# AdaLN weights through a ring of six buffers, and attention scores two steps ahead

**Profiler page.** How to read it: one execution, slowest core, us unless ns; L and a number is a source line. 1 busy time by engine, 2 the same in 40 slices (tenths; PEclk the granted TensorE clock), 3 DMA queues, 4 the chain that set the end, 5 groups by cost and what they waited for, 6 DMA issues and landing times. The chain is left out here.

```text
span 1820.4 us, 29486 instructions
## 1 busy us (share of the span) xinstructions
PE 1670.2 (92%) x11660; PEld 1551.8 (85%) x11660; DVE 967.7 (53%) x1738; ACT 573.2 (31%) x906; POOL 210.3 (12%) x197
## 2 busy tenths in 40 slices
PE   5996997989999999999998757999999999999996
PEld 3993444979999999999898527999999999999996
DVE  1437675787754475445874796323772232232338
ACT  3215565244231222122373214322252212211221
POOL 0000121332350155013000110000000000000000
PEclk8996999989999999999999788999999999999998
DMA  9521663512443344333238975122132222222212
GB/s 302 117 75 65 204 219 97 97 47 70 130 136 96 96 130 136 98 89 109 81 119 241 284 229 180 55 69 70 59 97 76 69 82 72 79 76 64 71 46 58
DMA packets 278176, 204.37 MB, mean 112 GB/s; under 512 B 35704, under 2 KB 243568, under 8 KB 278064
## 3 DMA queue, kind: packets, MB, share of 16 engines
q1 hardware_dynamic: 249024, 166.65, 31.4%
q10 hardware_dynamic: 25040, 29.70, 5.1%
q0 software_dynamic: 4000, 6.43, 1.5%
HBM read 178.10 MB, written 24.64 MB: 111 GB/s over the span
## 5 line engine op out<-in xcount | busy, mean ns | idle before, releaser
L497 PE MATMUL PS<-XH,WH 128*128 128x320 f32 x2112 | 489.0, 313 | 20.2 <-DVE XL L1088 7.7
L497 PE MATMUL PS<-XH,WL 128*128 128x320 f32 x2112 | 485.5, 311 | 0.0
L497 PE MATMUL PS<-XL,WH 128*128 128x320 f32 x2112 | 485.4, 311 | 0.0
L497 PEld LDWEIGHTS PS<-XH,WH 128*128 128x128 f32 x2112 | 357.4, 190 | 21.8 <-issue 10.6
L462 ACT ACTIVATE WH<-RAW 128x1024 fp32r<-128x1024 f32 x188 | 198.4, 1057 | 555.8 <-PE PS L497 555.3
L497 PEld LDWEIGHTS PS<-XL,WH 128*128 128x128 f32 x2112 | 357.7, 190 | 0.0
L497 PEld LDWEIGHTS PS<-XH,WL 128*128 128x128 f32 x2112 | 356.9, 190 | 0.0
L720 DVE TENSOR_TENSOR HT<-PS,GT 128x640 f32<-128x640 f32 x52 | 42.8, 824 | 421.5 <-PE PS L497 419.4
L467 DVE TENSOR_TENSOR WL<-RAW,WH 128x1024 fp32r<-128x1024 f32 x188 | 242.1, 1313 | 3.8 <-ACT WH L462 2.8
L497 PE MATMUL PS<-HH,WH 128*128 128x320 f32 x832 | 190.5, 310 | 0.0
L497 PE MATMUL PS<-HH,WL 128*128 128x320 f32 x832 | 189.7, 309 | 0.0
(11 more groups left out here) (258 smaller groups left out, 1722.5 us busy)
## 6 DMA issues: line engine op xcount, KB each, us to landing
RAW<-in_ffn_w SPq DMA_DIRECT2D x120, 512.0 KB
RAW<-in_w_ada SPq DMA_DIRECT2D x72, 512.0 KB
c_scratch<-G ACTq DMA_DIRECT2D x32, 256.0 KB, 3.5
b_scratch<-BP ACTq DMA_DIRECT2D x16, 512.0 KB, 2.6
RAW<-in_ssm_w_glu SPq DMA_DIRECT2D x16, 512.0 KB
CPL<-c_scratch SPq DMA_DIRECT2D x8, 1024.0 KB, 5.1
ADA<-in_w_ada SPq DMA_DIRECT2D x12, 512.0 KB
RAW<-in_ffn_w SPq DMA_DIRECT2D x16, 384.0 KB
```

The source lines that it names most:

```text
L497: ins = nc.tensor.matmul(PS[:, 2 * u + h, 0:HALF], w[:, u, k, :], m[:, k, HALF * h:HALF * h + HALF], start=start, stop=stop)
```

**Timings so far.**

- time, median of 3 runs: 1819.56 us (1815.31 to 1821.83)
- the profiled execution's own time: 1822.19 us
- its span in the profile: 1820.4 us
- TensorE matmul busy: 1670.2 us (92%)
- VectorE busy: 967.7 us (53%)
- ScalarE busy: 573.2 us (31%)
- granted TensorE clock, mean: 0.951
- first transposition of attention (step 0): at 143.33 us
- first dense product after attention: at 318.70 us

**Computes.**

```python
def ada_params(cvec, w, b):
    m = (jax.nn.silu(cvec) @ w + b).reshape(cvec.shape[0], 6, 1, D_MODEL)
    return [m[:, i] for i in range(6)]

def trunk_layer(x, mods, mixer, ln_g, ln_b, w1, w3, w2):
    sh1, sc1, g1, sh2, sc2, g2 = mods
    out, extra = mixer(modulate(x, sh1, sc1))
    x = layer_norm(DN_ALPHA * x + g1 * out, ln_g[0], ln_b[0])
    x = layer_norm(DN_ALPHA * x + g2 * swiglu(modulate(x, sh2, sc2), w1, w3, w2), ln_g[1], ln_b[1])
    return x, extra

def sink_softmax(s, sink):
    m = jnp.maximum(jnp.max(s, -1, keepdims=True), sink)
    p = jnp.exp(s - m)
    return p / (jnp.sum(p, -1, keepdims=True) + jnp.exp(sink - m))

# latent attention, one block of 128 queries: cached context keys (not rotated) and up to
# three blocks of rotated latent keys within +-128 tokens; 16 heads, 4 key heads of 64
s_ctx = jnp.einsum('nqkgd,nskd->nkgqs', qp, k_ctx) * scale
s_loc = jnp.where(valid, jnp.einsum('nqkgd,nskd->nkgqs', qr, kj) * scale, NEG_INF)
p = sink_softmax(jnp.concatenate([s_ctx, s_loc], -1), sink_b)
o = einsum(p[..., :L], v_ctx) + einsum(p[..., L:], vj)
```

**Change tried.** The AdaLN panels of the attention pass go through six buffers: the four of RAW and two more, placed over the tail of QKVT (the transposed values and last keys), which may be loaded once the keys are rotated and step 3's scores are made. Each buffer has its own semaphore. Scores are made two steps ahead instead of one, so the score buffer S holds three steps instead of two, and they are made after the transpositions of a step instead of before. The AdaLN groups stand in steps 1 and 3 to 13 instead of 4 to 15, after the value products. Queries are rotated for one step (pair) at a time, three steps ahead. ScalarE copies the attended values of a step out at the beginning of its next step.

```diff
-ADA_APART = ADA_FIRST - SLOTS
+ADA_APART = ADA_SECOND - SLOTS
+ADA_RING = SLOTS + 2
...
+        ADAQ, _e = place("ADAQ", [P, ADA_RING - SLOTS, 2, 4 * P], at=e - 4 * 4 * TOK)
...
-        S, e = place("S", [P, 8, 4 * P], at=e)
+        S, e = place("S", [P, AHEAD * 4, 4 * P], at=e)
...
+        def ring_panel(p):
+            slot = p % ADA_RING
+            return (ADAQ[:, slot - SLOTS] if slot >= SLOTS else
+                    RAW[:, slot].rearrange("p k m -> p (k m)").rearrange("p (k n) -> p k n", k=2))
+
+        def load_ada_ring(sp):
+            for p in range(ADA_SECOND - ADA_FIRST):
+                slot = p % ADA_RING
+                if p < SLOTS:
+                    sp.wait_ge(hi_ready, ADA_SECOND_AT - SLOTS + 1 + p)
+                    sp.wait_ge(lo_ready, ADA_SECOND_AT - SLOTS + 1 + p)
+                elif p < ADA_RING:
+                    sp.wait_ge(att_keys, 2)
+                    sp.wait_ge(att_s, 4 * 4)
+                else:
+                    sp.wait_ge(ada_done, ADA_FIRST + p - ADA_RING + 1)
+                layer, col = divmod(ADA_FIRST + p - p % SLOTS, MODQ)
+                w = I["w_ada"][layer].rearrange("(u k p) n -> u p k n", p=P, u=SLOTS)
+                sp.dma_start(ring_panel(p), w[p % SLOTS][:, :, P * col:P * col + SLOTS * P]).then_inc(ring_in[slot], 64)
...
-        ADA_STEPS = list(range(4, 16))
+        ADA_STEPS = [1, *range(3, 14)]
...
@@ dve_queries
-            cos = ROPE[:, 0, tok].unsqueeze(1).to_broadcast([P, 4, P])
-            sin = ROPE[:, 1, tok].unsqueeze(1).to_broadcast([P, 4, P])
+            cos = ROPE[:, 0, tok].unsqueeze(1).to_broadcast([P, 2, P])
+            sin = ROPE[:, 1, tok].unsqueeze(1).to_broadcast([P, 2, P])
+            v.wait_ge(att_keys, 2)
             if turn >= 4:
-                v.wait_ge(att_s, 8 * (turn - 2) + 8)
-            dve_rotate(QR[:, turn % 2, :, :], queries(block, B), cos, sin,
+                v.wait_ge(att_s, 4 * (t - 4) + 4)
+            dve_rotate(QR[:, turn % 2, 2 * pair:2 * pair + 2, :], queries(block, B)[:, 2 * pair:2 * pair + 2], cos, sin,
...
@@ dve_attention
             dve_mask(0)
+            dve_mask(1)
             for t in range(len(STEPS)):
                 dve_normalize(t)
                 if t:
                     dve_attended(t - 1)
-                if t + 1 < len(STEPS):
-                    dve_mask(t + 1)
                 if t < 2:
                     dve_keys(t)
-                if t + 2 < len(STEPS) and t % 2 == 0 and STEPS[t + 2][0] is not None:
-                    dve_queries(t + 2)
+                if 4 <= t + 3 < len(STEPS):
+                    dve_queries(t + 3)
+                if t + 2 < len(STEPS):
+                    dve_mask(t + 2)
...
@@ act_attention
             act_exp(0)
+            act_exp(1)
             for t, (block, B, pair) in enumerate(STEPS):
                 kt = key_tiles(block)
                 if t:
-                    a.wait_ge(att_pv, t)
+                    high(t - 1)
...
-                if t + 1 < len(STEPS):
+                if t - 1 in ADA_STEPS:
+                    act_rows(GROUPS_IN[0] + ADA_STEPS.index(t - 1), 7)
+                if 2 <= t + 1 < len(STEPS):
                     act_exp(t + 1)
-                if t in ADA_STEPS:
-                    act_rows(GROUPS_IN[0] + ADA_STEPS.index(t), 7)
-                a.wait_ge(att_pv, t + 1)
-                a.activation(attended(XH, block, B, pair), pv_out().rearrange("p (j q) -> p j q", j=2), ACT.Copy).then_inc(att_oh, 1)
+            high(len(STEPS) - 1)
...
@@ pe_attention
             pe_scores(pe, 0)
+            pe_scores(pe, 1)
             for t, (block, B, pair) in enumerate(STEPS):
-                if t + 1 < len(STEPS):
-                    pe_scores(pe, t + 1)
...
                     ins.then_inc(att_tr, 1)
-                if t in ADA_STEPS:
-                    pe_ada(pe, GROUPS_IN[0] + ADA_STEPS.index(t), 7)
+                if t + 2 < len(STEPS):
+                    pe_scores(pe, t + 2)
                 pe.wait_ge(att_pt, 4 * t + 4)
...
                 ins.then_inc(att_pv, 1)
+                if t in ADA_STEPS:
+                    pe_ada(pe, GROUPS_IN[0] + ADA_STEPS.index(t), 7)
```

More of the change, by code:

```diff
@@ L44 @@
 QUAD = P // SLOTS
+AHEAD = 3
 PHASES = [(0, 8), (8, 8), (16, 6)]
@@ L220, in hybrid_step @@
         QKVT, e = place("QKVT", [P, 12, TOK], at=common_end)
+        ADAQ, _e = place("ADAQ", [P, ADA_RING - SLOTS, 2, 4 * P], at=e - 4 * 4 * TOK)
+        assert _e <= e
         VN, e = place("VN", [P, 5, 2 * P], at=e)
@@ L233, in hybrid_step @@
         SINK, e = place("SINK", [P, HEADS], at=e)
-        STAT, e = place("STAT", [P, 8, 8], at=e)
+        STAT, e = place("STAT", [P, 8, AHEAD * 4], at=e)
+        assert e <= nc.sbuf_usable_end, (e, nc.sbuf_usable_end)
         xh_at = common_end - 4 * 512 - 2 * KT * TOK * 4
@@ L312, in hybrid_step @@
         ada_x = sem("ada_x")
+        ring_in = [sem(f"ring_in{u}") for u in range(ADA_RING)]
         raw_in = [sem(f"raw_in{u}") for u in range(SLOTS)]
@@ L353, in hybrid_step @@
         kv_out = sem("kv_out")
+        att_keys = sem("att_keys")
         (att_t, att_kv, att_qrot, att_s, att_max, att_stat, att_exp, att_p, att_tr, att_pt,
@@ L568, in pe_ada @@
             a = SLOTS * group
-            before = 0 if a < ADA_FIRST else ADA_SECOND_AT if a < ADA_SECOND else ADA_THIRD_AT
+            before = 0 if a < ADA_SECOND else ADA_THIRD_AT
             if group:
@@ L573, in pe_ada @@
             apart = sum(i < scan for i in SCAN_APART)
+            ring = SLOTS * (group - GROUPS_IN[0]) if GROUPS_IN[0] <= group < GROUPS_IN[2] else None
             buf = ADAX[:, :] if scan in SCAN_APART else ADA_BUF[group if group < GROUPS_IN[0] else 0]
@@ L576, in pe_ada @@
                 for u in range(SLOTS):
-                    if k == 0 and 0 < group < GROUPS_IN[0]:
+                    if k == 0 and ring is not None:
+                        pe.wait_ge(ring_in[(ring + u) % ADA_RING], 64 * ((ring + u) // ADA_RING + 1))
+                    elif k == 0 and 0 < group < GROUPS_IN[0]:
                         pe.wait_ge(ada_in[group - 1], 64 * SLOTS)
@@ L582, in pe_ada @@
                         pe.wait_ge(raw_in[u], 64 * (group + 1 - apart) + 16 * before - (16 * ADA_APART if group else 0))
-                    ins = nc.tensor.matmul(PS[QUAD * u:QUAD * u + QUAD, bank, :], SC[:, 2 * u + k, :], buf[:, u, k],
+                    ins = nc.tensor.matmul(PS[QUAD * u:QUAD * u + QUAD, bank, :], SC[:, 2 * u + k, :],
+                                           buf[:, u, k] if ring is None else ring_panel(ring + u)[:, k],
                                            start=(k == 0), stop=(k == 1))
@@ L1187, in dve_keys @@
             v = nc.vector
-            v_link(dve_rotate(KR[:, B, :], QKVT[:, 8 + B, CTX:TOK], ROPE[:, 0, :], ROPE[:, 1, :], SWAP[:, :]))
+            dve_rotate(KR[:, B, :], QKVT[:, 8 + B, CTX:TOK], ROPE[:, 0, :], ROPE[:, 1, :], SWAP[:, :]).then_inc(att_keys, 1)
         def queries(block, B):
@@ L1213, in dve_queries @@
             tok = slice(block * P, block * P + P)
-            cos = ROPE[:, 0, tok].unsqueeze(1).to_broadcast([P, 4, P])
-            sin = ROPE[:, 1, tok].unsqueeze(1).to_broadcast([P, 4, P])
+            cos = ROPE[:, 0, tok].unsqueeze(1).to_broadcast([P, 2, P])
+            sin = ROPE[:, 1, tok].unsqueeze(1).to_broadcast([P, 2, P])
+            v.wait_ge(att_keys, 2)
             if turn >= 4:
-                v.wait_ge(att_s, 8 * (turn - 2) + 8)
-            dve_rotate(QR[:, turn % 2, :, :], queries(block, B), cos, sin,
-                       SWAP[:, :].rearrange("p (a t) -> p a t", a=4)).then_inc(att_qrot, 1)
+                v.wait_ge(att_s, 4 * (t - 4) + 4)
+            dve_rotate(QR[:, turn % 2, 2 * pair:2 * pair + 2, :], queries(block, B)[:, 2 * pair:2 * pair + 2], cos, sin,
+                       SWAP[:, 0:2 * P].rearrange("p (a t) -> p a t", a=2)).then_inc(att_qrot, 1)
         def dve_mask(t):
             block, B, pair = STEPS[t]
-            v, width, c = nc.vector, P * key_tiles(block), 4 * (t % 2)
-            if t >= 2:
-                v.wait_ge(att_tr, 4 * (t - 2) + 4)
+            v, width, c = nc.vector, P * key_tiles(block), 4 * (t % AHEAD)
+            if t >= AHEAD:
+                v.wait_ge(att_tr, 4 * (t - AHEAD) + 4)
             for j in range(4):
@@ L1271, in act_exp @@
             block, B, pair = STEPS[t]
-            a, width, c = nc.scalar, P * key_tiles(block), 4 * (t % 2)
+            a, width, c = nc.scalar, P * key_tiles(block), 4 * (t % AHEAD)
             a.wait_ge(att_stat, t + 1)
@@ L1280, in act_attention, with high @@
             a = nc.scalar
+            def high(t):
+                block, B, pair = STEPS[t]
+                a.wait_ge(att_pv, t + 1)
+                a.activation(attended(XH, block, B, pair), pv_out().rearrange("p (j q) -> p j q", j=2), ACT.Copy).then_inc(att_oh, 1)
             act_exp(0)
+            act_exp(1)
             for t, (block, B, pair) in enumerate(STEPS):
```

(14 more changed lines are left out.)

**Predicted.** The prediction took TensorE's own in-order work, with waits for AdaLN weights still landing, to bound the attention steps. It summed 16 + 6 - 3 = 19 us less, so 1800 us, range 1792 to 1811 us.

**Effect.** The edit saved 1.6% of the run time.

The changed kernel takes 1792.36 us, median of four runs (1789.77 to 1793.89), against 1818.20 us for four runs of the kernel before; the ratio is 0.9842, 95% interval 0.9822 to 0.9862, which is 28.7 us less on 1818.2 (25.8 us by the two medians). The forecast was 1800 us, 19 us less, with a range from 1792 us. So the direction was right and the size a third too small.

A forecast was written before the change was run, and what follows sets the result against it.

The forecast's parts named there:

- 16 us for the landing waits: AdaLN product groups in middle attention steps: most waiting for weights goes, 1.3 to 2 us in eleven groups, say 16 us.
- 6 us for the ends of attention: Context and last steps: two groups moved, scores two steps ahead; those six steps give about 1 us each.
- 3 us for VectorE's extra work: VectorE: doubled rotation instructions, plus keys, three query rotations and one mask pass before step 4, cost about 3 us.
- the transfers are not at their limit: AdaLN weight loads: 229 GB/s at share 0.67, so 342 GB/s, 6.1 us per 2.1 MB group against 9.8 us a step.
- The way to a slower kernel: Panels five and six delay later loads, longer VectorE pass stretches steps: twenty steps cost 10 us more, about 1829 us.

**Why the kernel became faster, and where the prediction was off.**

**The main cause is the two extra buffers for the AdaLN weights, worth 19.1 of the 28.7 us.** Before, the four panels of a group of AdaLN products could only start to load when the group before had used them, and TensorE, which works in order, stood in the middle of each group until they had landed. The twelve groups of the kernel before took 47.3 us on TensorE by its timeline, against 12 x 1.86 = 22.3 us unhindered, so 25.0 us were waiting. With the changed kernel cut back to four buffers, the ratio to the kernel before was 0.9947 instead of 0.9842: the buffers are worth 0.0105, or 19.1 us of the 28.7 us. With the six buffers alone put into the old kernel the ratio was 0.9895, again 19.1 us (interval 10.5 to 27.6 us). In the traces the same step is worth 18.3 us of the attention stage in the new order and 20.2 us in the old. With five buffers the stage stood between (156.1 us, with 168.2 for four and 149.9 for six).

The forecast added 16 us for the landing waits and 6 us for the ends of attention, and took off 3 us for VectorE's extra work. By the ratios the terms came to 19.1 us and 9.6 us, so about 3 of the missing 10 us are in the first term and 6 to 7 in the other two.

**The prediction's "the transfers are not at their limit" was right, but its price for them was not.** It divided the rate of a stretch by the share of busy DMA time, 342 GB/s, and so had 6.1 us for the 2.1 MB of a group. Once a group's loads flow they move 397 to 401 GB/s (four microseconds each, in the changed kernel and in it with four buffers), which would be 5.2 us; by the same traces the rest is start and landing. What counts for the ring is the whole: with four buffers in the new order the next group was complete 8.6 us after the last product of the one before, and a step takes 8.15 us when nothing waits. With six buffers the step shrank to 8.15 us (from 10.2 us on average in steps 8 to 13) and the weights still landed in time.

**The first term, 16 us for the landing waits, was mis-sized.** It took the 22.1 us of the weight load's wait in the list of waits as the measure and shaved it to 1.3 to 2 us for each of eleven groups. The right measure was the length of each group from its first product to the next instruction, minus the unhindered length. It gives 2.3 us a group, 25.0 us in all. The list of waits had another 5.7 us for the same landings on the matmul, left out of the sum (the two lines overlap in part, since together they exceed 25.0 us), and the prediction had then cut the 22.1 us to 16 without a row that says so. It had quoted the better number itself: a group of 4.3 us against one of 1.92. The runs put 18 to 20 us of the 25 in the result. With the landing waits gone the next limit shows: in the old order with six buffers, the scores of every second step waited 0.5 to 0.9 us for rotated queries. That these waits are all of the difference is not shown.

**The second and third terms, 6 us for the ends less 3 us for VectorE's extra work, gave 3 us where 10 us were measured; this is the larger miss.** The changed kernel's stage is 10.0 us shorter than that of the old order with six buffers: 0.5 us up to step 4, 1.3 to step 8, 2.7 in steps 8 to 13, 1.8 in steps 14 and 15, and 3.7 us after. So the ends gave 7.3 us, near the 6 us of the forecast; the middle steps, put at nothing, gave 2.7 us; and the 3 us for VectorE were not lost. Against the kernel before with four buffers in both, new order and placement are worth 11.9 us of the stage and 9.6 us of the time.

- The 3 us charged to VectorE did not appear. The keys, rotations and masks moved ahead of step 4 did not delay it: step 4 starts 29.5 us after the first scores, against 30.0 us in the kernel before. Rotating a whole turn at once in the changed kernel did not make it faster: the stage took 156.0 us in place of 149.9, of which about 3 us stand in steps with equal clock and the rest in steps with a lower one. The times of these two kernels, by ratio 0.9866 and 0.9842, are not apart by their intervals, and there is one trace of each, so that rotating by pair gains time is likely and not shown. The many short instructions do cost VectorE more in sum than the long ones (16 instructions of a kind at 0.43 us each for 256 elements a partition, against 8 at 0.69 us for 512), but they halve the piece that stands in front of the next mask, and in the context steps and the last steps TensorE waits for what follows it.
- The new order gave gains in the middle steps as well, where the prediction had none: 8.15 us a step against 8.6 us in the old order with six buffers, and VectorE's wait for exponentials fell to 4.7 us from the 28.5 us of that kernel.
- Placing two groups of products in the context steps gave 3.3 us of the stage, about as foreseen in size. With them back in steps 14 and 15, 1.2 us more were spent before step 4 and 2.4 us more up to step 8, and 1.3 us less after step 16. The loss up to step 8 goes with the clock: with the products in the context steps TensorE's granted clock was 0.83 of full speed from 150 to 160 us and 1.00 in the next 10 us; without them 0.50 and 0.67.

**The way to a slower kernel did not occur.** It had panels five and six, which wait for the rotated keys and the scores of step 3, holding up every later load. In the changed kernel's queue they were issued at 151.23 us, 13 us before the group of step 3 needed them.

What stays open is how the remaining 10 us divide between the scores two steps ahead and the rotation by pair: the old order with six buffers and rotation by pair had a stage of 157.6 us, 2.3 us less than without, with one chance landing wait of 2.6 us in it.

**What to carry to other kernels.**

Where an in-order engine takes weights that stream through a small ring, measure the landing wait as the length of each use minus its unhindered length, not as one line of the list of waits, and compare the period with the time from the last use of a buffer to its next landing. Here that was 8.6 us for four loads of 512 KB; the rate at full share alone would have said 5 to 6 us. With a ring of one group, that time and a part of the group's own use have to fit into one period (the middle steps took 9.4 us with four buffers, 8.15 us with six). Two more buffers removed the wait and one more removed two thirds of it, and dead memory of the same stage can serve. When the wait goes, the next one is usually close behind (here rotated queries and exponentials), so look at what a longer lookahead gives once the ring is there: in this kernel 2.7 us in the middle steps, where TensorE's wait for rotated queries shows only once the landing wait is gone.

**What the runs showed of the hardware.**

TensorE's clock in the context steps went with one group of products. With none until step 4, TensorE was busy 5.90 us in the ten from 150 to 160 us and the granted clock was 0.50, the lower of its two levels, 1.2 GHz. With one group from 151.24 us, which ran for 2.99 us behind transpositions, scores and value products, it was busy 7.35 us and the clock rose to 1.00, 2.4 GHz, before step 2's transpositions, and stayed there through steps whose waits were up to 2.40 us. The transposition pair of step 2 took 0.52 us in place of 0.69. The other traces agree: from 150 to 160 us the granted clock was 0.50 in all four kernels without a group in step 1 (the kernel before among them), and 0.71 to 0.87 in the four with one. The rise did not always last: with the queries of a turn rotated at once the clock was back at 0.50 from 163 to 166 us. The Trainium skill, "TensorE: Matmul & The Clock Gate", section "The HAM clock gate", says that "the default state is throttled, and activity releases the throttle"; by that rule the added work is what raised the clock, and the traces agree.

The DMA queue's rate is not one number. The loads of one group of four 512 KB panels moved 226 GB/s in their first two microseconds (218 to 220 us, changed kernel with four buffers) at a share of 0.89, then 401 GB/s at 1.05 (a share above 1 says how rough it is in a short stretch). Dividing GB/s by share over a long stretch gave 342 and 347 GB/s, between the two.
